# Attention heads in four tiles: the forgetting heads' V column projected at the beginning of its own tile, and five columns instead of six in front of the first tile

## The edit

The fox V column (5) is no longer projected one tile ahead. `mixer_start` projects five columns for tile 0: pairs (3, 4) and (0, 1), and column 2 alone in two units of four row blocks; ten units instead of twelve. The half with `hh` 0 of each tile now projects columns 5 (of its own tile), 3 and 4 (of the next), the other half 0, 1 and 2 of the next. The last tile gets a `project(0)` of its own column 5. The total of projected columns, units and bytes is as before. The transposes of V wait for one count more of `hold_ready`, which is the hold of column 5 just projected. In the last tile `parts(0)` moves behind the transposes, and SP issues the doubling of q and k two units earlier. The sum of squares and the forget logits move one unit towards the beginning of `mixer_start`.

```diff
+U_TILE = U_MIX + TILE_UNITS - 2
...
-MIX_PAIRS = [(3, 4), (2, 5), (0, 1)]
-MIX_FIRST = [(2, 0), (2, 1), (2, 2), (3, 0), (3, 1), (3, 2), (0, 2), (0, 1), (1, 2), (0, 0), (1, 0), (1, 1)]
-MIX_BANK = [0, 1, 7, 4, 6, 5]
+MIX_PAIRS = [(3, 4), (0, 1)]
+MIX_FIRST = [(2, 0), (2, 1), None, (3, 0), (3, 1), (0, 1), (1, 1), (0, 0), (1, 0), None]
+MIX_V = [u for u, unit in enumerate(MIX_FIRST) if unit is None]
+MIX_BANK = [0, 1, 7, 4, 6]
+TILE_COLS = [[5, 3, 4], [0, 1, 2]]
...
             def qk_split(tile, kind):
                 first = isinstance(tile, int) and tile == 0
-                act.wait_ge(hold_ready, (2, 4)[kind] if first else 6 * tile + 3 * kind)
+                act.wait_ge(hold_ready, (2, 4)[kind] if first else 6 * tile + (3, 1)[kind])
...
                     def project_out(g):
-                        if more:
-                            dve.wait_ge(w_used, U_MIX + TILE_UNITS + 6 * hh + 2 * g + 2 + TILE_UNITS * j)
-                            hold_tile_column(3 * hh + g, G_BANK[:, :])
+                        if more or (hh, g) == (0, 0):
+                            dve.wait_ge(w_used, U_TILE + 6 * hh + 2 * g + 2 + TILE_UNITS * j)
+                            hold_tile_column(TILE_COLS[hh][g], G_BANK[:, :])
...
                 for kk in range(2):
-                    for j in range(3):
-                        mix(j, kk)
-                for j in range(3, TILE_UNITS):
+                    mix(0, kk)
+                    mix(1, kk)
+                    mix_v(2, kk)
+                mix_v(2, 2)
+                mix_v(2, 3)
+                for j in range(3, U_TILE - U_MIX):
+                    if j in MIX_V:
+                        for kk in range(4):
+                            mix_v(j, kk)
+                        continue
                     mix(j, 0)
                     mix(j, 1)
-                    if j == 7:
+                    if j == 6:
                         sum_rows(N_MIX_PRE, bank[2])
-                    if j == 8:
+                    if j == 6:
...
-                    if not more:
+                    if hh == 1 and not more:
                         first_logits()
                     project(0)
-                    parts(0)
-                    if more:
+                    if hh == 1:
+                        parts(0)
+                    if hh == 0 or more:
                         first_logits()
                     if hh == 0:
-                        pe.wait_ge(hold_ready, 6 * j + 4)
+                        pe.wait_ge(hold_ready, 6 * j + 5)
                         pe.wait_ge(o_added, 2 * hd + 1)
                         v_transpose(0)
                         v_transpose(1)
+                        parts(0)
```

More of the change, by code:

```diff
@@ L501, in double_fx, with tile_unit @@
                                  plain(f4[64 + hd:64 + hd + 33:32, :])).then_inc(fx_doubled[hh], 16)
-            for tile in range(1, TILES):
+            def tile_unit(tile, j):
+                c = TILE_COLS[j // 6][j % 6 // 2]
+                kh = j % 2
+                at = 512 * c + (tile if c == 5 else tile + 1) * P
+                u = U_TILE + TILE_UNITS * tile + j
+                load_unit(u, u % SLOTS, w_in[:, 4 * kh:4 * kh + 4, at:at + P], 4)
+            for tile in range(TILES - 1):
                 for j in range(TILE_UNITS):
-                    c, kh = divmod(j, 2)
                     if j == 5:
[L507 to L511, removed]
+                        double_k(tile)
+                    if j == (5 if tile else 6):
+                        double_fx(tile)
+                    tile_unit(tile, j)
+            tile_unit(TILES - 1, 0)
+            tile_unit(TILES - 1, 1)
             w_out = t["w_out"][0].rearrange("(k p) n -> p k n", p=P)
             for r in range(PARTS):
-                if r == 5:
+                if r == 3:
                     double_k(TILES - 1)
@@ L606, in split_hi @@
                     act.wait_ge(raw_loaded[slot], 16 * (u // SLOTS + 1))
-                    if U_MIX <= u < U_MIX + TILE_UNITS:
-                        act.wait_ge(raw_loaded_2nd[slot], 16 * ((u - U_MIX) // SLOTS + 1))
+                    if U_MIX <= u < U_TILE and MIX_FIRST[u - U_MIX]:
+                        pairs = [v for v in range(u - U_MIX + 1) if MIX_FIRST[v] and (U_MIX + v) % SLOTS == slot]
+                        act.wait_ge(raw_loaded_2nd[slot], 16 * len(pairs))
                 else:
@@ L855, in mixer_start @@
             def mixer_start():
-                for j in range(EARLY, 9):
-                    ahead(U_MIX, 0, TILE_UNITS, j)
-                    if j == 7:
[L859 to L863, removed]
+                act.wait_ge(wf_zero, 1)
+                act.wait_ge(wf_loaded, 16)
+                act.activation(wf_part[0], wf_raw, ACT.Copy).then_inc(wf_hi, 1)
+                ahead(U_MIX, 0, TILE_UNITS, 6)
+                factor(N_MIX_PRE, 0, bank[2], D)
                 act.sem_inc(a_exp, 1)
@@ L1455, in mixer_start @@
             def mixer_start():
[L1456 to L1460, removed]
+                dve.wait_ge(wf_hi, 1)
+                dve.tensor_tensor(wf_part[1], wf_raw, plain(wf_part[0]), SUB).then_inc(wf_lo, 1)
+                ahead(U_MIX, 0, TILE_UNITS, 6)
                 dve.memset(scan_ones, 1.0).then_inc(f_step, 1)
@@ L1468, in hold_pair @@
                     for c in MIX_PAIRS[cp]:
-                        hold_tile_column(c, bank[MIX_BANK[c]][:, :], first_v if c in (2, 5) else hold_ready)
-                hold_pair(2)
+                        hold_tile_column(c, bank[MIX_BANK[c]][:, :])
+                hold_pair(1)
                 dve.wait_ge(f_done, 1)
@@ L1957, in mixer_start, with start @@
                 pe.wait_ge(y_copied, 4)
+                def start(c):
+                    if c not in started:
+                        started.add(c)
+                        if MIX_BANK[c] in (4, 7):
+                            pe.wait_ge(ln_done, SUM_AT[N_FFN1_POST] + 2)
+                        if MIX_BANK[c] < 4:
+                            pe.wait_ge(x_ready, updated(1, MIX_BANK[c]))
                 def mix(j, kk):
@@ L1970, in mix @@
                         c = MIX_PAIRS[cp][cc]
[L1971 to L1976, removed]
+                        start(c)
                         last = blocks(bank[MIX_BANK[c]][:, :], (U_MIX + j) % SLOTS, 256 * kk + P * cc,
@@ L2026, in project @@
                     def project(g, halves=(0, 1)):
-                        if not more:
+                        if not more and (hh, g) != (0, 0):
                             return
```

50 lines of the change are left out of this document (34 added, 16 removed).

## The program it belongs to

```
proj = h @ w_in                      # 1024 -> six groups of 512 columns, and 8 forget logits
q_sb, k_sb, v_sb, q_fx, k_fx, v_fx   # 8 heads of 64 in each group
o_sb = stick_breaking(q_sb, k_sb, v_sb)      # softplus of the scores, a cumulative sum over keys
o_fx = forgetting(q_fx, k_fx, v_fx, fcum)    # softmax of logits plus a decay
merged = concat(rms_norm(o_sb), rms_norm(o_fx)) @ w_out
```

## Where the time went without the edit

| | |
|---|---|
| median of 3 runs | 1053.36 us (1053.36 to 1054.11) |
| the profiled execution, its own time | 1053.56 us |
| its span in the trace | 1051.7 us |
| TensorE busy | 1038.6 us, 99% of the span |
| VectorE busy | 785.5 us, 75% |
| ScalarE busy | 558.4 us, 53% |
| mean granted TensorE clock | 0.997 of full |

### One profiled run, no edit

The page is one execution under the profiler, slowest core; times in us unless marked ns, Lnnn a source line. Parts: engine busy times, 40 slices in busy tenths (PEclk is TensorE's granted clock), DMA queues, the critical chain, the costliest instruction groups (busy, mean ns, idle before and its releaser), DMA issues.

```text
span 1051.7 us, 16615 instructions
## 1 busy us (share of the span) xinstructions
PE 1038.6 (99%) x6118; PEld 923.7 (88%) x6118; DVE 785.5 (75%) x1107; ACT 558.4 (53%) x922; POOL 10.0 (1%) x33
## 2 busy tenths in 40 slices
PE   9999999999999999999999999999999999999997
PEld 7889999998888878888888888889999998888886
DVE  6889888864343789796969889899888865454655
ACT  6634444343333558686869846544444344344645
POOL 1000000000002000000000000000000000000000
PEclk9999999999999999999999999999999999999999
DMA  6353423303323233232312122263423305444002
GB/s 213 94 175 106 135 81 106 98 21 111 95 94 100 61 100 90 62 88 58 85 51 61 56 85 81 83 188 108 134 81 105 97 21 162 144 135 159 1 21 80
DMA packets 99948, 100.59 MB, mean 96 GB/s; under 512 B 6672, under 2 KB 82192, under 8 KB 99888
## 3 DMA queue, kind: packets, MB, share of 16 engines
q1 hardware_dynamic: 99472, 99.47, 31.2%
q10 hardware_dynamic: 416, 0.30, 0.1%
HBM read 94.44 MB, written 2.10 MB: 92 GB/s over the span
## 4 chain that ended last, share of the span: by engine, by line
PE 87%; DVE 6%; ACT 4%; issue 2%; DMA 0%; DVEq 0%; ACTq 0%
PE bank L1758 27%; PE bank L1759 27%; PE bank L1760 27%; PE bank L2100 2%; DVE w_r L1110 1%; PE bank L2115 1%; DVE scratch L1656 1%; ACT scratch L847 0%; DVE big L1436 0%; DVE big L1453 0%; PE bank L2064 0%; ACT scratch L845 0%; DVE big L1433 0%; DMA gains<-in_gains 0%; DVE acc L1130 0%
## 5 line engine op out<-in xcount | busy, mean ns | idle before, releaser
L1110 DVE TENSOR_TENSOR w_r<-w_raw,w_r 128x512 fp32r<-128x512 f32 x204 | 138.0, 688 | 134.2 <-ACT w_r L611 128.6
L1758 PE MATMUL bank<-big,w_r 128*128 128x512 f32 (+1 forms) x676 | 236.1, 349 | 0.1
L1759 PE MATMUL bank<-big,w_r 128*128 128x512 f32 (+1 forms) x676 | 235.1, 348 | 0.0
L1760 PE MATMUL bank<-big,w_r 128*128 128x512 f32 (+1 forms) x676 | 235.0, 348 | 0.0
L611 ACT ACTIVATE w_r<-w_raw 128x512 fp32r<-128x512 f32 x204 | 125.3, 627 | 182.4 <-PE bank L1760 179.1
L1758 PE MATMUL bank<-big,xg 128*128 128x256 f32 (+1 forms) x728 | 214.2, 294 | 0.0
L1760 PE MATMUL bank<-big,xg 128*128 128x256 f32 (+1 forms) x728 | 213.7, 294 | 0.0
L1759 PE MATMUL bank<-big,xg 128*128 128x256 f32 (+1 forms) x728 | 213.7, 293 | 0.0
L666 ACT ACTIVATE xg<-over 128x1024 fp32r<-128x1024 f32 x72 | 75.4, 1055 | 143.4 <-DVE over L1199 90.0
L1758 PE MATMUL bank<-xg,w_r 128*128 128x512 f32 x378 | 150.1, 397 | 0.6 <-DVE scratch L1427 0.6
L1759 PE MATMUL bank<-xg,w_r 128*128 128x512 f32 x378 | 147.4, 390 | 0.0
(11 more groups left out here) (204 smaller groups left out, 1270.1 us busy)
## 6 DMA issues: line engine op xcount, KB each, us to landing
w_raw<-in_ffn_w_down SPq DMA_DIRECT2D x88, 256.0 KB, 2.7
over<-in_ffn_w_gate SPq DMA_DIRECT2D x24, 512.0 KB, 4.1
over<-in_ffn_w_up SPq DMA_DIRECT2D x24, 512.0 KB, 5.4
w_raw<-in_w_in SPq DMA_DIRECT2D x36, 256.0 KB, 3.1
w_raw<-in_ffn_w_up SPq DMA_DIRECT2D x24, 256.0 KB, 2.8
w_raw<-in_ffn_w_gate SPq DMA_DIRECT2D x23, 256.0 KB, 2.8
w_raw<-in_ffn_w_up SPq DMA_DIRECT2D x8, 512.0 KB, 5.8
w_raw<-in_ffn_w_gate SPq DMA_DIRECT2D x8, 512.0 KB, 6.8
```

Of the source, the lines that this page charges most:

```text
L1110: dve.tensor_tensor(w_slot(1, slot, 0, 4 * P), w_raw[:, slot, :], plain(w_slot(0, slot, 0, 4 * P)), SUB).then_inc(w_lo, 1)
L1758: pe.matmul(dst, w_hi_ap, m_hi, start=start, stop=False, skip_group_check=True)
L1759: pe.matmul(dst, w_lo_ap, m_hi, start=False, stop=False, skip_group_check=True)
L1760: return pe.matmul(dst, w_hi_ap, m_lo, start=False, stop=stop, skip_group_check=True)
```

## Measured

Slower: a run takes 0.92% more time than it did.

The changed kernel takes 1063.49 us (median of six executions, 1062.49 to 1064.33), the kernel before 1053.68 us in the same comparison (six, 1053.28 to 1054.11). The ratio is 1.0092, with a 95% interval of 1.0079 to 1.0105: slower, by 9.8 us. The forecast was 1063.0.

The account below looks back on a forecast made before the run. TensorE was taken as the bound, busy 1038.6 of 1051.7 us. Tile 0 +0.5, tiles 1 and 2 +3.6, last tile +3.7 and clock +1.5 made +9.3 us on 1053.56: 1062.9, rounded 1063; range 1057 to 1068.

Parts of the forecast that it names:

- `mixer_start`: Start of the kernel: 24 matmuls fewer save 5.43 us, waits for input low parts return 3.85; `first_scores` 1.9 us earlier.
- the 0.6 at row block 5: In `mixer_start`: TensorE waits 0.6 us for VectorE's low part of row block 5.
- Tile 0: First tile: transposes stand 3.85 us waiting for column 5's hold, scan starts 0.7 us later; +0.5 us in total without clock.
- Tiles 1 and 2: Middle tiles: transposes wait for VectorE's late hold, 1.8 us lost anew in each; +3.6 us together.
- The 0.2 taken for the column order: Tiles 1 and 2: ScalarE waits for q and k of the half's own columns, delaying the hold by 0.2 us.
- the rival with 0.08: Losses don't add, VectorE running free of TensorE over a whole tile: +5.7 or +4.2 us, 1057.8 to 1059.3; chance 0.08.
- The last tile: Last tile: 5.4 us of projection added, waits of 0.7 and 1.6 replace 2.33 + 1.5; +3.7 us.
- The clock: Half clock behind tile 0's stand costs 1.5 us, with ends 0 and 1.7; none taken for the other tiles.
- its upper end: Most that half clock behind tile 0's stand could cost: 1.7 us, from 3.42 us at half clock.
- What a filled gap is worth: Last tile of the kernel before: filling TensorE's gap wins at most 2.33 of waiting + 1.5 of clock = 3.8 us.
- The rule on transposes: Tiles 1 and 2: if transposes don't count as clock activity, 0.8 us of them lengthens the quiet stretch to 2.6 us.

Follow-up runs that it names:

- e4: The changed kernel with the third group's first half ahead of the first group's last two V pieces in `mixer_start`: 1063.56 us.
- e3: The changed kernel with VectorE's hold of column 5 right behind `softplus_lo`, ahead of two units' low parts (tile 0) or `out_lo(1)` (other tiles): 1057.29 us.
- e2: The changed kernel with transposes and `parts(0)` behind the scan on TensorE, and the split of V behind the softmax's operations on ScalarE and VectorE: 1054.45 us.
- e5: The changed kernel with 16 pairs of dummy matmuls in front of the transposes of tile 0: 1061.36 us.
- e1: The kernel before, with 9 pairs of dummy matmuls in the gap of the last tile, in front of the transposes: 1053.71 us.
- e6: e2 with the first logits of the last tile ahead of the new projection there: 1054.66 us.
- e8: e3 with 11 pairs of dummy matmuls in front of the transposes of tile 0: 1055.85 us.
- e7: e6 with half the forget-logit matmuls ahead of unit 6's, accumulator clearings behind the softplus, and 9 pairs of dummies in tile 0's stand: 1054.6 us.

## Looking back

### Why the prediction was right

- **`mixer_start`.** Predicted waits at row blocks 7, 2 and 3 were 1.6, 0.55 and 1.1 us, listed 1.33, 0.30 and 0.85, each 0.25 less; the 0.6 at row block 5 doesn't appear in the list, and is 0.14 us in the starts of the rows, behind a gap of 0.29 that wasn't foreseen. The moments at which TensorE goes on are right all the same: 9.90, 19.30 and 21.77 us after the first row, predicted 9.9, 19.3 and 21.8, since VectorE's pace sets them (e4). 0.16 of the 0.25 is how the list measures, up to the drawn end of a row; by the starts TensorE stood 1.48, 0.45 and 1.00 us, and came 0.1 later than worked out. `first_scores` stands 1.88 us nearer to the first row than in the earlier trace rows (35.91 against 37.79 us), predicted 1.9.
- **Tile 0.** Stand 3.71 us, predicted 3.85; loss up to the middle of the tile, clock included, 1.89 us, predicted 2.0. The prediction took the stand whole, as the distance from TensorE's arrival to the end of the hold, and the runs divide it: 1.2 us are the hold's place behind work that nobody wants so early (e3), the other 2.5, two thirds, are the late softplus and the hold itself. That the hold matters only through TensorE's order is shown by e2.
- **Tiles 1 and 2.** Predicted +1.8 each with waits of about 1.8; measured +1.84 each with listed waits of 1.67 and 1.65, 0.16 more by the starts. The 0.2 taken for the column order is there: from the second-half scan of the tile before to the hold are 27.47 us (435.09 to 462.56), before 27.26 (433.39 to 460.65). The losses add, as the rival with 0.08 denied.
- **The last tile.** Waits predicted 0.7 and 1.6, measured 0.37 and 1.49; the loss predicted 3.7, measured 3.57.
- **The clock.** I took 1.5 us in tile 0 and none in the other tiles. In the profiled execution that is about what the rows show (a scan of 4.53 us instead of 2.96; 1.66 us in e5). In the median it is 2.1 us (e5), which is beyond the 1.7 that I had called its upper end. The changed kernel has two groups of executions as well: 1062.49 and 1062.63 us with a mean clock of 0.998, and 1063.31 to 1064.33 with 0.996; e4 repeats it, 1062.73 with 0.998 and 1063.47 to 1064.04 with 0.996. I argue, and have not shown, that the slower ones fall to half clock for longer or in a second place. It hangs on tile 0's stand, since filling that alone brings all five executions to 1061.07 to 1061.49.
- **What a filled gap is worth.** "At most 2.33 + 1.5 = 3.8 us" counted the 1.5 of clock as time. For the kernel before that is too much: e1 gives the clock back and gains 0.3 us in the rows, since V's low part is the next to be late; it begins there 2.6 us behind the scan's start (568.52 against 565.96). In the changed kernel the transposes come late enough that VectorE makes that part before the scan:

```profile
575.08 1.29 DVE L1458 TENSOR_TENSOR big<-bank,big 128x512 fp32r<-128x512 f32 x2
```

  It begins 1.7 us ahead of the scan at 576.76, and no wait follows. So the scan's clock counts there, and the forecast's +3.7, worked out from the ends of the two scans, held.
- **The rule on transposes** in the Trainium skill (TensorE: Matmul & The Clock Gate, Part 4: PE-mode transpose), by which they don't count as activity in the way matmuls do, would have spoken for half clock in tiles 1 and 2. The profiled execution has none there. One execution is no case against the rule, since the clock doesn't follow the stand alone: a stand of 1.82 us without transposes behind it brought the clock down in e2's profiled execution and not in e6's, and one of 2.52 us with transposes didn't in e3's. No run here tells whether transposes count.

Against the 9.3 us forecast the rows of the profiled execution give 9.1 (8.95, and 0.19 that it was ahead at the start of the mixer), term by term within 0.15; the median gives 9.8. The 0.5 between forecast and median is of the size of the clock's 0.6.

### What to carry to other kernels

Work that is moved to where its result is wanted needs not only its own matmuls in place, but also the eviction that hands it over: look where that instruction stands in the other engine's queue, and count as loss what stands ahead of it there and keeps it behind its consumer. If it can't be moved, put its consumer behind work that depends on something else; here that took back 8.9 of 9.8 us. And before counting a stretch at half clock as time to be won, look for who is late next behind it: the same 1.5 us was worth 1.7 in the rows of tile 0 (2.1 in the median), where TensorE is the bound again at once, and 0.3 in the rows of the last tile of the kernel before.

### What the runs showed of the hardware

The same program with the same stand goes into the lower clock in some executions and not in others. e2 and e6 have executions at 1054.3 to 1054.75 and others at 1056.3 to 1056.9, e3 at 1055.7 and at 1057.1 to 1057.7: about 2 us apart, with nothing in between. The length of the stand doesn't decide it by itself: after 1.82 us the scan took 4.54 us in e2's profiled execution and 2.99 in e6's, after 2.52 us 2.97 in e3's. With dummy matmuls in the stand the two groups become one (e8, and e7, whose 11 executions lie within 0.6 us). The kernel before has mean clocks from 0.997 to 1.000 over its 56 executions, and is 0.7 to 0.8 us longer in the median at 0.998 or less than at 0.999 or more beside e1 to e4 and e5 to e7 (1054.04 against 1053.28, 1054.12 against 1053.42), and 0.4 beside e8 (1053.87 against 1053.46). A median over a few executions of such a kernel can be either group, and only the list of single times shows it.
